# Sample outer products on all 128 rows behind the head output, and an earlier place for some loads, in a two-layer RetNet and gMLP step on 8 cores

## What was changed

The key tile and the value tile of the outer products now have 128 rows. GpSimd zeroes them once at the start; the data of the 16 tokens lies in rows 0 to 15, and both halves of the product read all rows. ScalarE copies q, k and v of the samples once each and not twice. In a chunk `ret_out` comes ahead of `outer`. SyncE issues the cos and sin of block n + 1 at chunk 0 ahead of the state, where it was chunk 2 behind it. GpSimd issues x of block 3 at n = 2, and slabs 3 to 5 two chunks later each. In the output projection of layer 0 the reload of the gated tile stands ahead of the store of a finished row tile; the last two gated stores and the loads behind them come one and two steps later; the bf16 copy of the samples' rows stands ahead of the tile's own copy on ScalarE, and its transposes are one step later on TensorE.

```diff
-NR = 48
+NR = 16
...
-        vsb = [at(f"vsb{i}", b0 + 9792 + 1024 * i, [NR, 512], BF16) for i in range(2)]
-        kmb = [at(f"kmb{i}", b0 + 11840 + 512 * i, [NR, 256], BF16) for i in range(2)]
+        vsb = [at(f"vsb{i}", b0 + 9792 + 1024 * i, [128, 512], BF16) for i in range(2)]
+        kmb = [at(f"kmb{i}", b0 + 11840 + 512 * i, [128, 256], BF16) for i in range(2)]
...
-                pe.matmul(p0, kmb[w % 2][0:NS, 0:128], vsb[h % 2][0:NS, :], start=True, stop=True)
-                pe.matmul(p1, kmb[w % 2][32:NR, 128:256], vsb[h % 2][32:NR, :], start=True, stop=True).then_inc(su_full, 1)
+                pe.matmul(p0, kmb[w % 2][:, 0:128], vsb[h % 2][:], start=True, stop=True)
+                pe.matmul(p1, kmb[w % 2][:, 128:256], vsb[h % 2][:], start=True, stop=True).then_inc(su_full, 1)
...
                     if g >= 0:
+                        ret_out(g)
                         outer(g)
-                        ret_out(g)
...
-                if tc == 14:
+                if tc == 15:
                     take(('strn', 'x', 0), Z)
                     pe.wait_ge(sxb_act, 1)
                     transposes(Z, xsb, 8, NS, strn_full)
...
-                for lo in (0, 32):
-                    act.activation(sqk[lo:lo + NS, :], src[0:NS, :], AF.Copy).then_inc(sp_act, 1)
+                act.activation(sqk[0:NS, :], src[0:NS, :], AF.Copy).then_inc(sp_act, 1)
...
+                if tc == 13:
+                    act.wait_ge(sln_dve, 1)
+                    act.activation(xsb[:], Rs[:], AF.Copy).then_inc(sxb_act, 1)
                 x1_bf16(tc - 1)
...
-                if tc == 13:
-                    act.wait_ge(sln_dve, 1)
-                    act.activation(xsb[:], Rs[:], AF.Copy).then_inc(sxb_act, 1)
                 x1_T(tc - 2)
...
-            pool.memset(sqk[:], 0.0).then_inc(sqk_pool, 1)
+            for i in range(2):
+                pool.memset(vsb[i][:], 0.0).then_inc(sqk_pool, 1)
+                pool.memset(kmb[i][:], 0.0).then_inc(km0_pool, 1)
...
-                    if n == 1 and c in (0, 2):
-                        load_x(2 + c // 2)
-                    if n == 2 and c < 3:
-                        load_slab(3 + c)
+                    if n in (1, 2) and c == 0:
+                        load_x(n + 1)
+                    if g in (6, 7, 8):
+                        load_slab(g - 3)
...
+                    if c == 0 and n + 1 < NU:
+                        load_cs(n + 1)
                     load_state(g + 3)
...
-                    if c == 2 and n + 1 < NU:
-                        load_cs(n + 1)
...
                     if n == NU and c > 0:
+                        load_gated(c + 2)
                         store_R(c - 1)
-                        load_gated(c + 2)
...
+                load_gated(tc + 2)
                 store_R(tc - 1)
-                load_gated(tc + 2)
-                if tc == 4:
+                if tc == 5:
                     store_gated(NG - 2)
                     store_gated(NG - 1)
+                if tc == 6:
                     sp.wait_ge(po_full, NG)
```

More of the change, by code:

```diff
@@ L56, in _consts @@
     c['dmask'] = dm.reshape(128, NS * NS)
-    c['dk16'] = np.tile(np.eye(NS, dtype=f32) / 16.0, (3, 1))
+    c['dk16'] = np.eye(NS, dtype=f32) / 16.0
     gl = [float(np.exp(f32(128.0) * lg[h])) for h in range(H)]
@@ L288, in build_program @@
         sqk_pool = sem("sqk_pool")
+        km0_pool = sem("km0_pool")
         rope_pool = sem("rope_pool")
@@ L376, in bank_read @@
             if k == 'sp':
-                return sp_act, 5 * a[0] + (5 if a[0] < 4 else 4)
+                return sp_act, 3 * a[0] + (3 if a[0] < 4 else 4)
             if k == 'sy':
@@ L505, in outer @@
                 pe.wait_ge(km_pool, w + 1)
-                pe.wait_ge(sp_act, 5 * h + 4)
-                pe.matmul(p0, kmb[w % 2][0:NS, 0:128], vsb[h % 2][0:NS, :], start=True, stop=True)
-                pe.matmul(p1, kmb[w % 2][32:NR, 128:256], vsb[h % 2][32:NR, :], start=True, stop=True).then_inc(su_full, 1)
+                pe.wait_ge(sp_act, 3 * h + 2)
+                pe.matmul(p0, kmb[w % 2][:, 0:128], vsb[h % 2][:], start=True, stop=True)
+                pe.matmul(p1, kmb[w % 2][:, 128:256], vsb[h % 2][:], start=True, stop=True).then_inc(su_full, 1)
             def read_outs(w):
@@ L736, in sample_in @@
                 if h == 0:
-                    act.wait_ge(sqk_pool, 1)
+                    act.wait_ge(sqk_pool, 2)
                 else:
                     act.wait_ge(qkb_dve, h)
-                for lo in (0, 32):
-                    act.activation(sqk[lo:lo + NS, :], src[0:NS, :], AF.Copy).then_inc(sp_act, 1)
+                act.activation(sqk[0:NS, :], src[0:NS, :], AF.Copy).then_inc(sp_act, 1)
                 if h >= 2:
                     act.wait_ge(su_full, NS * (h - 1))
-                for lo in (0, 32):
-                    act.activation(vsb[h % 2][lo:lo + NS, :], src[32:32 + NS, :], AF.Copy).then_inc(sp_act, 1)
+                act.activation(vsb[h % 2][0:NS, :], src[32:32 + NS, :], AF.Copy).then_inc(sp_act, 1)
                 if h >= 2:
@@ L759, in sample_out_half @@
                     act.wait_ge(yt_pool, len(ugs))
-                act.activation(syo[li], bank[home[('sy', li)]][32:NR, :], AF.Copy).then_inc(spo_act, 1)
+                act.activation(syo[li], bank[home[('sy', li)]][32:32 + NS, :], AF.Copy).then_inc(spo_act, 1)
             def sample_normal(h):
@@ L943, in sample_rope @@
             def sample_rope(h):
-                dve.wait_ge(sp_act, 5 * h + 2)
+                dve.wait_ge(sp_act, 3 * h + 1)
                 dve.wait_ge(dve_seq, seq[0])
@@ L1152, in vector_program @@
                             if hf == 1 and 1 <= j < 5:
-                                dve.wait_ge(sp_act, 20 + j)
+                                dve.wait_ge(sp_act, 12 + j)
                                 m = step(dve.bn_stats(sstt[:, j - 1, :], gvs[:, (j - 1) * 512:j * 512]))
@@ L1275, in sample_key @@
                     pool.wait_ge(su_full, w - 1)
-                pool.tensor_scalar(kmb[w % 2][:], qkb[h % 2][:, 256:512], dk16[:, u:u + 1], 1.0, ALU.mult, ALU.mult).then_inc(km_pool, 1)
+                else:
+                    pool.wait_ge(km0_pool, 2)
+                pool.tensor_scalar(kmb[w % 2][0:NS, :], qkb[h % 2][:, 256:512], dk16[:, u:u + 1], 1.0, ALU.mult, ALU.mult).then_inc(km_pool, 1)
             def gated(g):
@@ L1292, in sample_gated @@
                 pool.wait_ge(son_act, h + 1)
-                pool.wait_ge(sp_act, 5 * h + 5)
+                pool.wait_ge(sp_act, 3 * h + 3)
                 pool.tensor_tensor(gts[:, h * 512:(h + 1) * 512], son[:], ssg[h % 2][:], ALU.mult).then_inc(sgt_pool, 1)
```

## What the kernel has to compute

```python
def _retention_block(q, k, v, s0, lg):
    ...
    scores = jnp.einsum('bihd,bjhd->bhij', q, k) * decay[None]
    o = jnp.einsum('bhij,bjhe->bihe', scores, v)
    ...
    o = o + jnp.einsum('bihd,bhde->bihe', q, s0) * cross[None, :, :, None]
    ...
    s1 = jnp.exp(L * lg)[None, :, None, None] * s0 + jnp.einsum('bjhd,bjhe->bhde', k_dec, v)
    return o, s1

# layer 0, mixer: for the prompt and for the samples
h = x @ w_in
q, k, v, g = jnp.split(h, [RET_QKW, 2 * RET_QKW, 2 * RET_QKW + RET_VW], axis=-1)
# rotary on q and k (cos and sin of the position), then the block above over chunks of 128
o = ((o - mu) * lax.rsqrt(var + LN_EPS)).reshape(B, L, RET_VW) * gn_gain
y = (jax.nn.silu(g) * o) @ w_out
# layer 1, mixer
y = gelu(u) * (w_s mixed over layer_norm(gelu(v))) * silu(g) @ w_out
# after each mixer
xp = _layer_norm(ALPHA * xp + fp, ln_gain[i], ln_bias[i])
```

## The kernel as it stood

| | us |
|---|---|
| median of 3 timed runs | 1172.01 |
| the profiled execution, its own time | 1165.47 |
| its span, core 1 (the slowest) | 1163.5 |
| spans of cores 0, 2, 3 | 1154.5, 1153.5, 1162.0 |
| spans of cores 4, 5, 6, 7 | 1157.9, 1147.9, 1160.4, 1155.9 |
| TensorE busy on core 1 | 1090.7 (94%) |
| VectorE busy on core 1 | 778.9 (67%) |
| DMA busy share on core 1, 75 to 100 us | 0.97 |
| granted TensorE clock on core 1, 75 to 100 us and 100 to 520 us | 0.73 and 1.00 |

### Its profile

One profiled execution on the slowest core, in us unless ns is written; L12 is line 12 of the kernel. 1 busy time (PEld: TensorE's weight loads), 2 busy tenths in 40 slices (PEclk: granted clock), 3 DMA queues, 4 the chain that ended last, 5 costly groups with the idle time before them and its releaser, 6 DMA issues.

```text
span 1163.5 us, 20793 instructions; the slowest of 8 cores (1147.9 to 1163.5 us)
## 1 busy us (share of the span) xinstructions
PE 1090.7 (94%) x5866; PEld 498.2 (43%) x5866; DVE 778.9 (67%) x1191; ACT 455.8 (39%) x665; POOL 523.1 (45%) x708
## 2 busy tenths in 40 slices
PE   3977999999999999999989899999999999999996
PEld 1333444444444444444434344444444444444443
DVE  1445677677777667767767875755567759755687
ACT  0543565655555555554422243333310233333200
POOL 4254656766576657664422210533332107543322
PEclk9998999999999999999999899999999999999998
DMA  9999686658766686579796559733335533822232
GB/s 152 211 211 210 199 230 192 199 168 210 211 205 181 190 223 184 187 215 246 244 273 188 163 116 176 162 67 70 70 71 177 135 73 63 191 56 58 74 110 110
DMA packets 72285, 188.28 MB, mean 162 GB/s; under 512 B 7104, under 2 KB 15648, under 8 KB 65728
## 3 DMA queue, kind: packets, MB, share of 16 engines
q1 hardware_dynamic: 46272, 98.73, 28.4%
q0 software_dynamic: 8496, 54.66, 27.2%
q10 hardware_dynamic: 17408, 33.56, 7.6%
HBM read 180.57 MB, written 61.01 MB: 208 GB/s over the span
## 4 chain that ended last, share of the span: by engine, by line
PE 76%; DMA 8%; DVE 5%; issue 4%; POOL 3%; ACT 2%; SPq 1%; DVEq 0%; POOLq 0%; ACTq 0%
PE ps L666 18%; PE ps L543 15%; PE ps L637 8%; PE ps L424 8%; PE ps L436 7%; PE ps L426 7%; DMA sb_XT<-xT 3%; DMA sb_sinb<-sinT 2%; PE ps L473 2%; PE ps L507 2%; PE ps L468 1%; PE ps L407 1%; PE ps L648 1%; DMA sb_gTi<-gscr 1%; PE ps L460 1%
## 5 line engine op out<-in xcount | busy, mean ns | idle before, releaser
L666 PE MATMUL ps<-sb_XT,sb_slab 128*128 128x512 bf16 x1024 | 230.8, 379 | 1.3 <-DVE sb_tanh L1195 1.3
L666 PEld LDWEIGHTS ps<-sb_XT,sb_slab 128*128 128x128 bf16 x1024 | 97.7, 98 | 108.9 <-issue 1.7
L1402 POOL TENSOR_TENSOR sb_YT<-sb_gelu,sb_mixt 128x512 bf16<-128x512 f32 x64 | 81.3, 1270 | 134.2 <-DVE sb_mixt L1184 134.2
L424 PE MATMUL ps<-sb_XT,sb_slab 128*128 128x512 bf16 x512 | 122.5, 383 | 16.5 <-DMA sb_XT<-xT 15.1
L426 PE MATMUL ps<-sb_slab,sb_XT 128*128 128x512 bf16 x512 | 125.1, 390 | 4.4 <-DMA sb_slab<-w 4.4
L543 PE MATMUL ps<-sb_slab,sb_gTi 128*128 128x512 bf16 x512 | 117.7, 388 | 5.6 <-DMA sb_gTi<-gscr 5.6
L436 PE MATMUL ps<-sb_slab,sb_XT 128*128 128x512 bf16 x512 | 120.9, 379 | 0.0
L1283 POOL TENSOR_TENSOR sb_gt<-sb_on,sb_sg 128x512 bf16<-128x512 f32 x64 | 81.3, 1270 | 72.9 <-ACT sb_on L731 61.6
L637 PE MATMUL ps<-sb_slab,sb_XT 128*128 128x512 bf16 x512 | 111.3, 379 | 0.0
L543 PE MATMUL ps<-sb_slab,sb_YT 128*128 128x512 bf16 x512 | 111.2, 379 | 0.0
L725 ACT ACTIVATE sb_s1b<-sb_stu 128x1024 bf16<-128x1024 f32 x64 | 67.6, 1056 | 92.7 <-DVE sb_stu L927 92.7
(11 more groups left out here) (155 smaller groups left out, 1801.3 us busy)
## 6 DMA issues: line engine op xcount, KB each, us to landing
sb_slab<-w POOLq DMA_DIRECT2D x47, 1024.0 KB, 12.6
sb_stu<-st SPq DMA_DIRECT2D x64, 512.0 KB, 5.1
ss<-sb_stu ACTq DMA_DIRECT2D x64, 512.0 KB, 6.0
gscr<-sb_gTo SPq DMA_DIRECT2D x64, 128.0 KB, 5.0
sb_gTi<-gscr SPq DMA_DIRECT2D x16, 512.0 KB, 6.6
sb_R<-x SPq DMA_DIRECT2D x16, 512.0 KB, 7.9
x1scr<-sb_R SPq DMA_DIRECT2D x16, 512.0 KB, 3.9
sb_R<-x1scr SPq DMA_DIRECT2D x16, 512.0 KB, 4.3
```

The source lines that it names most:

```text
L424: ins = pe.matmul(pt, col[s % 6][:, i, k, :], XT[:, b, k, :], start=(k == 0), stop=(k == 7))
L666: ins = pe.matmul(pt, col[sl % 6][:, t, k, :], XT[:, 2 * hf + bl, k, :], start=(k == 0), stop=(k == 7))
L1402: pool.tensor_tensor(YT[:, 4 * u[1] + u[2], 512 * u[3]:512 * u[3] + 512], gelu[q % 3][:], mixt[q % 2][:], ALU.mult).then_inc(yt_pool, 1)
```

## Forecast, written ahead of the run

The prediction took TensorE to bound the kernel, its matmuls back to back through nearly the whole span. Its terms, 13 + 10 + 9 = 32 us of 1172, gave 1140 us, with a range of 1129 to 1156 us.

## On the chip

Run time went down by 0.9%.

| | before | after |
|---|---|---|
| median, us | 1169.91 (8 runs) | 1160.76 (8 runs) |
| ratio after / before | | 0.991, 95% interval 0.9882 to 0.9939 |
| the profiled execution, us | 1165.47 | 1158.45 |
| its span, us | 1163.5 (core 1) | 1156.9 (core 3) |
| core 1, core 5, us | 1163.5, 1147.9 | 1145.2, 1152.4 |

The change makes the kernel faster by 0.9%, some 10 us (7 to 14), where 32 us were forecast.

A forecast was written before the change was run, and what follows sets the result against it.

The forecast's parts named there:

- the outer products: Projection's end to the head output's second step: 0.2 us lost into and out of 16-row matmuls, 64 times, 13 us gained.
- the loads at the start: Cos and sin load goes out about 15 us earlier, x and slabs out of its way; slowest core gains perhaps 10 us.
- the end of layer 0: Samples' copy wait of 4.6 us goes, about 2 us of low clock, some 3 of 5.6 for gated tiles: 9 us.
- VectorE would free the bank in time: Outer products in the new order: VectorE gets the product 0.6 us later at most; state's bank has over 0.8 to spare.
- The sin wait of 12.9 us: Start of the kernel, core 1: TensorE stood 12.9 us behind VectorE for the sin load; some 15 us with low clock.
- Its way to the other side: DMA full until 100 us: time waited for again at next x, state or slab, another core stalled some 15 us; 1157 us.

## Looking back

### Why the prediction was wrong

The prediction had three terms: 13 us from the outer products, 10 us from the loads at the start, 9 us from the end of layer 0. The last two came out in size; the first did not come, and in its place stands a small cost: with 128 rows two outer products hold TensorE for 0.43 us, where two of 16 rows, which run together, hold it for 0.32, and the wait ahead of them is as long with either. That is the main reason why the kernel got faster by 0.9%, from 1169.91 to 1160.76 us, and not by 2.7%: 13 us forecast and a cost of some 4 us in their place are 17 of the 22 us that are missing.

**The outer products, 13 us: the step that failed.** The prediction took 0.85 us from the end of the projection to the second step of the head output, took away three matmuls at 0.215 us, and called the rest of 0.2 us a loss going into and out of the 16-row matmuls, which all 128 rows would end. It put the wait ahead of them at nothing, and it did not count that the two run together. By start times on that core (262.16, 262.45, 262.78 and 263.00 us) the interval is 0.29 + 0.33 + 0.22 us. First comes a wait of 0.29 us ahead of the outer product: it writes the two banks that the update has just filled, and VectorE's addition of 1.22 us reads them until 0.46 us before the start. (The chain before shows 0.14 us of this, as it counts the projection to its last record's end.) With 128 rows as the one edit the outer product still started 2.02 us behind the projection's start, as before, where the eight matmuls take 1.73. Second, the two 16-row matmuls were no loss: they lie on rows 0 to 15 and 32 to 47, started within 0.01 us of each other and held TensorE for 0.32 us together, where two wide ones take 0.43 us. The last 0.22 us are a plain step. The Trainium skill, in TensorE: Matmul & The Clock Gate, Packing small matmuls, says that matmuls in different row tiles overlap, with about 4 ns from one start to the next; the trace agrees, with starts 0.01 us apart or less. So the wide rows take away an overlap. Alone they measured a ratio of 1.0031 (0.9997 to 1.0066) to the kernel before; in 48 chunks they cost 3.6 us, and out of the whole change again they brought it from 0.991 to 0.9876, with intervals that overlap. A cost of 4 us is what all three agree on; that they gain 13 us is ruled out by each.

The loss that the prediction named is there, about 0.2 us, and still the wide rows gain nothing by ending it. The step into the 16 rows is 0.10 us, seen once the head output is ahead of them and nothing else is waited for. The step out is 0.10 us too: matmuls on all rows start 0.32 us behind the pair, transposes on 16 rows only 0.22 us. The Trainium skill, in TensorEngine Tiling (Array Packing), Key Properties, says that a change of the tiling mode drains the engine. Gaps of 0.10 us at such a change agree with that, though no run here shows what the engine does in them. In the kernel before, the step in lay within the wait for the bank and cost nothing, and the overlap of the two, 0.21 us, is more than the step out. With the head output first the step in is bare, and a chunk whose pair is followed by a projection takes nearly the same either way: from the start of the last two head output matmuls to the projection 0.85 us with 16 rows (the order alone, core 3) and 0.87 with 128 (the changed kernel, core 3). Where four matmuls with 16 output columns follow, in every second chunk, it is 0.84 and 0.96 us, since the wide pair then has a gap of 0.10 us behind it. By an estimate, 24 times 0.12 us, this makes most of the 3.3 us in 48 chunks.

**The order, which the prediction gave no time of its own.** Putting the head output first does hide the 0.29 us, and alone it measured a ratio of 0.997 (0.9939 to 1.0), with 48 chunks at 379.7 us against 378.9. What it hides it pays again: the outer product comes later in the chunk, by 0.44 us with the order alone and by 0.56 us in the changed kernel (2.59 us from the projection's start to the second outer matmul, and 2.03 before). The prediction asked only if VectorE would free the bank in time, and it did. It didn't ask who stands behind VectorE: ScalarE, whose list has the copy of that state ahead of the next key copy, stood for it 1.60 us, and the update waited 0.15 to 0.26 us for the keys. With that copy moved behind the key copy in the changed kernel, the update's waits went and the ratio fell from 0.991 to 0.986 (0.9828 to 0.9892, from two runs), 48 chunks from 382.9 to 376.2 us on one core. A part of that is no cost of the order, as the kernel before waited for the key copy a little too, 1.5 us in 200 us on one core. The small new waits behind sample transposes (2.0 and 1.8 us in the changed kernel's whole span on each of cores 1, 3 and 5) were not tested.

**The loads, 10 us: right in size, and only in part in how it came about.** With the loads moved alone the kernel measured 0.9933 (0.9909 to 0.9957), 8 us. The sin wait of 12.9 us on one core went. From 100 to 130 us the DMA engines were then fully busy, and a state load took 29.34 us in its place, but no core then waited more than 4.8 us for it. In the whole change the same waits came to 7.0 us on one core and 4.9 us on the mean core, against 5.3 before, so there less of it can be seen in one profiled execution. The prediction took the gain as one of the slowest core alone; but over all the runs behind the ratio the mean of the eight cores' spans fell too, by 6.0 us, beside 8.3 us of the slowest core. Its way to the other side, that the time is waited for again at the next state or slab, came in part: the new wait is there, and smaller than what it replaced, 3.1 us on the mean core where 5.3 were. The waits explain some 2 of the 6 us on the mean core; the rest is open, and that the size came out near 10 us is in part luck.

**The end of layer 0, 9 us: right in size, with one wait not foreseen.** Alone it measured 0.992 (0.9891 to 0.995), 9 us. The wait for the samples' copy, 4.6 us, and those for the gated tiles, 4.7 us on core 3, went; 5.0 us for the last two row tiles came up behind them, which the prediction had not named. What went was larger than what came up: the gated tiles' waits went nearly whole, 4.7 us on the mean core before and 0.3 with this edit alone, where the prediction counted some 3. The clock fell less as well: from 590 to 690 us the granted clock on core 3 was 0.94 before and 0.97 with this edit alone. From the last update to the end of the kernel the mean core of the profiled executions took 599.6 us before and 592.6. That the term met the forecast is partly luck: the new wait, which it left out, and the rest of the gated tiles' waits, which it didn't count, nearly offset each other.

**The sum.** The two terms that held make 17 us measured one by one, and the order alone perhaps 3 more; together the three gave 14.5 us (0.9876), and the wide rows took some 4 of them, which leaves the 10 us measured. The terms need not add up, since each acts on the core that is then the slowest; with intervals of 3 us or more on each the rest isn't resolved.

### What to carry to other kernels

A stretch of a few matmuls that takes longer than their number at full rate has to be split by start times, one gap at a time, before the excess is given to the matmuls' shape: here the stretch held a wait for a bank, a step out of the small shape and an overlap, and their sum looked like a loss that full rows would end. Filling small matmuls up to all rows ends the steps between shapes, and with them the overlap of matmuls on different row groups; the change pays only if the steps are bare and dearer than that overlap. An order that hides a wait on one engine makes that engine's product later; follow it through the next engines' lists to the first thing that the critical engine needs of them, and move what stands in between.

### What the runs showed of the hardware

- Two matmuls of 16 rows by 512 columns on rows 0 to 15 and 32 to 47 that write different banks started together (258.88 us both) and held TensorE for 0.32 us; two of 128 rows took 0.43 us.
- A change from 128 rows to 16 left a gap of 0.10 us, and one from 16 back to 128 a gap of 0.10 us (0.32 us from the second 16-row matmul to the next on all rows, 0.22 us to transposes on 16 rows); the same gap stands ahead of the four matmuls of 16 output columns (L521) behind the wide pair: 259.51 + 0.22 = 259.73 to 259.82 us on core 3 after.
- A matmul that waited for a bank started 0.46 us after the end of VectorE's last use of it (the median of 323 in the kernel before, and the same with wide rows); with the head output first, where the use had ended at least 0.50 us before, the median wide outer product followed at the full rate, 0.22 us behind the matmul ahead of it.
- A state load of 512 KB took 29 us beside three weight slabs of 1 MB; its median over the whole kernel before was 5.1 us.
